# Asking for the long filter's tables after the first conditioning weights have landed

**Trace summary.** How to read it: one execution, slowest core, us unless ns; L and a number is a source line. 1 busy time by engine, 2 the same in 40 slices (tenths; PEclk the granted TensorE clock), 3 DMA queues, 4 the chain that set the end, 5 groups by cost and what they waited for, 6 DMA issues and landing times.

```text
span 2302.4 us, 20223 instructions
## 1 busy us (share of the span) xinstructions
PE 2053.8 (89%) x7285; PEld 961.8 (42%) x7285; DVE 669.2 (29%) x1759; ACT 425.7 (18%) x885; POOL 584.4 (25%) x605
## 2 busy tenths in 40 slices
PE   5999999989889999999999778977779999878784
PEld 2664544444444444444444234433434444323231
DVE  4224220243372222222121254145451111111105
ACT  2210011330101112111112111044212212111111
POOL 2000000000003445545455100000014555455531
PEclk9999999999989999999999889988889999999997
DMA  9325312250327999999999854252258999999995
GB/s 323 140 73 207 112 54 73 74 207 21 158 95 260 339 378 419 404 409 397 387 387 387 311 226 159 115 202 90 104 210 311 390 396 402 375 418 414 402 399 219
DMA packets 137367, 601.44 MB, mean 261 GB/s; under 512 B 23561, under 2 KB 24372, under 8 KB 84080
## 3 DMA queue, kind: packets, MB, share of 16 engines
q0 software_dynamic: 86912, 478.15, 52.4%
q1 hardware_dynamic: 46992, 118.57, 13.9%
q10 hardware_dynamic: 3360, 3.37, 0.5%
HBM read 580.41 MB, written 62.39 MB: 279 GB/s over the span
## 4 chain that ended last, share of the span: by engine, by line
PE 72%; DMA 16%; DVE 8%; ACT 2%; issue 2%; POOL 0%; DVEq 0%; SPq 0%; POOLq 0%; ACTq 0%
PE ps L838 51%; DMA arena<-in_exp_w_up,arena 13%; PE ps L1121 9%; PE ps L1138 4%; PE ps L1236 3%; PE ps L865 3%; PE ps L845 2%; DMA arena<-y_rows 1%; DMA arena<-in_w_ada 1%; DMA arena<-in_da_w_in 1%; DVE arena L2032 1%; DVE arena L2352 1%; ACT arena L1443 0%; ACT arena L1384 0%; PE ps L1204 0%
## 5 line engine op out<-in xcount | busy, mean ns | idle before, releaser
L838 PE MATMUL ps<-arena 128*128 128x512 f32 (+5 forms) x3282 | 1354.5, 574 | 57.4 <-DMA arena<-in_hy_freq 13.2
L838 PEld LDWEIGHTS ps<-arena 128*128 128x128 f32 (+2 forms) x3282 | 627.7, 206 | 670.4 <-issue 599.2
L1121 PE MATMUL ps<-arena 128*64 128x512 f32 x1216 | 291.6, 635 | 57.1 <-DMA arena<-in_exp_w_up,arena 57.1
L2225 DVE SCALAR_TENSOR_TENSOR arena<-ps,arena 128x256 f32<-128x256 f32 x90 | 60.4, 671 | 636.8 <-ACT arena L1611 636.8
L2398 POOL DMA_INDIRECT arena<-in_exp_w_gate,arena x122 | 123.5, 1013 | 400.9 <-PE ps L1121 199.8
L2446 POOL DMA_DIRECT2D h_rows<-arena x6 | 3.2, 539 | 806.1 <-DVE arena L1766 806.1
L1121 PEld LDWEIGHTS ps<-arena 128*64 128x64 f32 x1216 | 98.8, 145 | 225.6 <-issue 225.6
L1443 ACT ACTIVATE arena<-ps 128x512 f32<-128x512 f32 (+3 forms) x185 | 98.7, 546 | 447.2 <-PE ps L838 266.1
L845 PE MATMUL ps<-arena 128*128 128x128 f32 x535 | 96.2, 296 | 70.6 <-DVE arena L2341 19.8
L1611 ACT ACTIVATE arena<-ps 128x256 f32<-128x256 f32 x90 | 34.8, 387 | 668.8 <-PE ps L1121 337.6
L2218 DVE COPY arena<-ps 128x512 f32<-128x512 f32 x90 | 62.2, 691 | 305.4 <-PE ps L838 179.3
(11 more groups left out here) (230 smaller groups left out, 936.0 us busy)
## 6 DMA issues: line engine op xcount, KB each, us to landing
arena<-in_w_ada SPq DMA_DIRECT2D x24, 2048.0 KB, 8.9
arena<-y_rows POOLq DMA_DIRECT2D x24, 1024.0 KB, 8.2
arena<-in_ab_w_in SPq DMA_DIRECT2D x9, 2048.0 KB, 9.9
y_rows<-arena POOLq DMA_DIRECT2D x3, 4096.0 KB, 19.5
arena<-in_da_w_in SPq DMA_DIRECT2D x6, 2048.0 KB, 20.8
arena<-in_ab_w_out SPq DMA_DIRECT2D x3, 2048.0 KB, 8.0
arena<-in_exp_w_gate SPq DMA_DIRECT2D x6, 1024.0 KB, 20.0
arena<-in_exp_w_up SPq DMA_DIRECT2D x6, 1024.0 KB, 21.9
```

The source lines that it names most:

```text
L838: mm = nc.tensor.matmul(dst, l, r, start=(i == 0), stop=(i == last))
L1121: mm = nc.tensor.matmul(dst[j * HALF_SLOTS:(j + 1) * HALF_SLOTS, :], x[:, c * P + j * HALF_SLOTS:c * P + (j + 1) * HALF_SLOTS], w[j][:, :, ...
L2225: V.scalar_tensor_tensor(out=act_chunks(act[:, i, :]), in0=pairs_of(ps[:, 2 + i, ED:2 * ED]), scalar=slot_w[:, v:v + 1], in1=pairs_of(gsil ...
```

**Old kernel.**

| what | value |
|---|---|
| median of 3 runs | 2302.11 us |
| lowest and highest | 2298.4 and 2302.49 us |
| the profiled execution, its own time | 2304.27 us |
| its span | 2302.4 us |
| TensorE busy | 2053.8 us (89%) |
| TensorE's mean granted clock | 0.947 |
| DMA engines, 0 to 24 us | 7.12 MB, 297 GB/s |
| DMA engines, 24 to 32 us | 3.09 MB, 387 GB/s |

**Computes.**

```python
mod_x = jax.nn.silu(c) @ w_ada[i] + b_ada[i]
mod_c = jax.nn.silu(c_ctx) @ w_ada[i] + b_ada[i]
hx = rmsnorm(x, norm_mix[i]) * (1.0 + sx[1]) + sx[0]
hc = rmsnorm(ctx, norm_mix[i]) * (1.0 + sc[1]) + sc[0]
...
def hyena_filters(L, w1, b1, f1, w2, b2, f2, w3):
    ...
    h = jnp.sin(f1 * (z @ w1 + b1))
    h = jnp.sin(f2 * (h @ w2 + b2))
    h = (h @ w3).astype(F32)
    window = jnp.exp(-t_norm[:, None] * deltas[None, :])
    return h.reshape(L, HY_ORDER, 2, HY_WIDTH) * window[:, None, None, :]

def bidir_long_conv(u, h_fwd, h_bwd, skip):
    ...
    U = jnp.fft.rfft(uf, n=2 * L, axis=1)
    Hf = jnp.fft.rfft(hc, axis=0)
    y = jnp.fft.irfft(U * Hf[None], n=2 * L, axis=1)[:, :L]
```

**Change tried.** GpSimd waits, after the small filter operands and before the four tables, until the first block of conditioning weights has landed (`first["ada_0a"]` is block 0 of the stream). Nothing else is changed: the same transfers, on the same queues.

```diff
@@ -2555,6 +2555,7 @@
                     pool.dma_start(dst, src).then_inc(s, 16)
 
             load(filter_loads, filter_in)
+            wait_dense(pool, first["ada_0a"])
             load(taps_loads, taps_in)
             wait_dense(pool, first["u"])
             load(moe_loads, moe_in)
```

**Predicted.** The first 57 us were taken as a transfer-fed chain ordered by TensorE, with DMA engines full; 4.7 us earlier less about 1.1 us waiting keeps 3.6, shifting the rest about 3.5: 2302.1 - 3.5 = 2298.6 us, range 2294.5 to 2303.

**Effect.** The kernel needs nearly the same time, 0.26% less.

With the wait the kernel took 2294.73 us (median of 12 runs, 2290.61 to 2299.71), against 2300.6 us for the kernel before (12 runs beside them, 2296.45 to 2305.11). The ratio is 0.9974, with an interval of 0.9965 to 0.9982: 5.9 us, or 0.26%, faster. The forecast was 2298.6 us, a gain of 3.5 us, and "within 0.2%" as the likeliest class. It had started from 2302.1 us, the median of three runs of the kernel before; 1.5 of the 3.9 us between 2298.6 and 2294.73 are that start, and the measured time lies only 0.2 us inside the range that was given (2294.5 to 2303).

A forecast was written before the change was run, and what follows sets the result against it.

The forecast's parts named there:

- within 0.2%: Whole kernel: the forecast class of a time within 0.2% of before, chance 0.67, against 0.28 for faster and 0.05 for slower.
- The first block lands 4.8 us earlier: Kernel start: 1.84 MB moved behind the first in_w_ada block, at 387 GB/s; block at about 19 us, TensorE 4.7 us earlier.
- The token rows are ready from 24.5 us on, so nothing is gained or lost there: After TensorE's first conditioning product (5.7 us): the token rows it turns are ready from about 24.5 us, so nothing is lost.
- The third block can't land earlier than at 34.0 us, so 3.6 us are kept: Third conditioning block: lands near 34.0 us as before; its product, otherwise at 32.9, waits about 1.1 us, keeping 3.6 us.
- Tables in time: Four tables before the filter products: asked for near 19 us, landing near 31, wanted near 38, so no wait.
- The rest is shifted by the same amount: Filter products, VectorE's part and all behind: shifted by about 3.5 us, carried to the end with TensorE work at 89%.
- The way to the other side: Second and third blocks land 4.8 us late behind the tables; gain lost, pause with falling clock adds 3 us: 2305 us.

**Why the prediction was right in direction and too small.**

The main cause of the measured 5.9 us: with the four tables (1.84 MB) asked for behind the first conditioning block, TensorE reaches the transform of the filter 5.17 us earlier (51.50 against 56.67), the products behind it lose 1.2 us less at half clock, and of the 6.35 us that are there at 240.7 us the medians show 5.9 at the end. What sets the 5.17 us is the landing of the third block, for which TensorE now waits 1.45 us. With the tables asked for behind the second block, that wait was gone, the transform came at 50.12 and the kernel took 2293.81 us. With them behind the third, the tables themselves were late, the transform came at 61.42 and the kernel took 2303.06 us. For five places of the tables (all behind the second block; all behind the first, the change; the last filter weight in front; the other three in front; all behind the third block) a block of 64 products near 240 us was shifted by -7.5, -6.4, -4.9, -4.7 and +2.1 us against before, and the shift lies each time inside the interval of the measured ratio (-5.8, -6.0, -4.6, -2.1 and +4.4 us by its middle). That is a coarse check: an interval is 4 to 6 us wide, and with the other three tables in front the shift lies at its edge.

Point by point:

- *The first block lands 4.8 us earlier.* It was 7.9 us (15.71 against 23.62 at the first product). This term was mis-sized: all 1.84 MB were priced at 387 GB/s. It didn't enter the total, as the third block's landing cuts the gain off further on. With the last filter weight (512 KB, to 64 partitions) alone back in front, the first product came 3.2 us later and the engines moved 224 GB/s at a share of 1.01. With the other three tables (1.3 MB, all but the 4 KB skip row to 128 partitions) back in front it came 3.6 us later, at 407 GB/s in the same stage. Together that is 6.7 of the 7.9 us. The other 1.2 us are open; part can be spread, for in the three kernels with all tables behind a block the first product began at 15.71, 16.28 and 15.83 us, with nothing different ahead of it. The stages in which the trace of before falls to 299, 196 and 272 GB/s at a full share (10 to 16 us) were there to be read: they moved 0.79 MB less than 387 GB/s would have, which is 2.0 of the missing 3.1 us. The Trainium skill, "SBUF — State Buffer", section "Door 1: The DMA port swizzle", says that partitions 0 to 63 reach only 8 of the 16 ports into SBUF; by that rule a transfer to 64 partitions runs at half the rate. The trace agrees in direction, 224 against 387 GB/s with other queues beside it; no run here spread this table over 128 partitions, so the reason stays a likely one.
- *The token rows are ready from 24.5 us on, so nothing is gained or lost there.* They were ready from 22.5 us: the small filter operands shared the engines with the tables too, and TensorE got them at 11.29 instead of 13.23 us. Through the sine, the squares and the rows this moved the turns to 22.58. From the start of the turns to the third product TensorE needs 8.3 us (29.26 to 37.58 before). With rows at 24.5 us it would have come there at about 32.8 instead of waiting for 32.41, so this step was worth some 0.4 us.
- *The third block can't land earlier than at 34.0 us, so 3.6 us are kept.* This is the term of the sum that was mis-sized: the block landed at 32.3 us, and 5.2 us were kept. The mechanism is right: TensorE waits for this block (1.45 us, 1.1 forecast), and it limits the gain, as the tables behind the second block show by taking that wait away. Wrong was that it could land no earlier than in the kernel before. In the kernel before it was asked for at 3.73 us and landed 30.7 us later, at 34.4 and not at 34.0, so it came 2.2 us earlier. Two things were different. The engines moved more at the start: from 6 to 16 us the kernel before moved 311, 258, 299, 196 and 272 GB/s by stages of 2 us, the changed one 367, 248, 401, 371 and 385. That is 0.87 MB more, of which the tables' new place gives back 0.44 MB at 20 to 24 us; the 0.43 MB left are 1.1 us at 387 GB/s. And fewer bytes had gone by when the block landed, 10.83 MB against 11.14, the difference being on SyncE's queue; that is 0.8 us. Why the rate is higher over the whole, and not only shifted with the slow table, no run here shows.
- *Tables in time.* Right: landed at 28.2 us, wanted at 36.27. With the wait put behind the third block they landed at 39.4, and this step would have failed.
- *The rest is shifted by the same amount.* Right in the main, but for 1.2 us: TensorE idles 3.05 us ahead of the transform in both kernels, its clock falls from 2.4 to 1.2 GHz (granted 0.51 from 55 to 62 us before, 0.51 from 51.0 to 54.5 after), and the 72 products behind took 33.80 and 32.62 us, against 31.17 us with the clock at 1.00. That last is the kernel with the tables behind the third block, with a pause of 1.24 us. In the three other variants with the pause of 3.05 us they took 32.81, 33.50 and 33.56 us. The 1.2 us are there in the two traces, but five kernels with the same pause spread over just that much, so it stays open whether the change brings them in every execution; the sum that was forecast had no term for it.
- *The way to the other side: the tables take most of the engines' turns, the later blocks land late, a pause and a fallen clock follow, 2305 us.* It didn't happen to the change. What did come two blocks further was late tables, not late blocks: with the wait behind the third block TensorE stood 4.66 us, the clock fell to 0.51, and the kernel took 2303.06 us.

So the sum that was forecast as 3.5 us came out as 5.2 to the transform, by a third block that landed 1.7 us ahead of the forecast 34.0, and as 6.35 behind it, by the 1.2 us at the lower clock. The class "within 0.2%" was given the largest chance and was missed by that: 0.26%, with an interval of 0.18 to 0.35%.

**What to carry to other kernels.**

At the start of this kernel the transfers that are asked for first decide when TensorE can begin; a table that is wanted 20 us later should not share the engines with the first operand. Price what is moved away by the rate that the trace shows in its own stage, not by the best rate, and look first for full DMA engines that move few GB/s. Then find the next transfer on the chain: the gain ends there, and a wait that holds a table back for too long costs the pause and then the clock, here 4.7 us and 8.4 us, of which some came back later. One block earlier there was no such cost, but the last table landed only 0.2 us before it was wanted.

**What the runs showed of the hardware.**

- One table of 512 KB to 64 partitions brings all queues together to 219 to 229 GB/s for about 3 us in each of three kernels (10.5 to 13.5 us before and with that table alone in front, 24 to 27 with the other three in front), with the DMA share at 0.95 to 1.04; it slows what shares the engines with it and not only itself. In the three other kernels the dip goes with this table as well, each time about 5 us behind its issue: 239 GB/s at 20.5 to 23.5 us in the changed one, 232 at 26.5 to 29.5 with all tables behind the second block, and 218 at 31.5 to 34.5 behind the third, from which these 2 us are (last two numbers: DMA share, GB/s):

```profile
32.00:34.00 2.00, 2.00 (x12) 0.46 (x8) 0.00 (x0) 0.00 (x0) 0.00 (x0) 1.00 0.96 209
```

- Between 17 and 20 us of the kernel before, GpSimd's queue (q0, the tables) and SyncE's (q1, the conditioning blocks) shared the engines' time nearly evenly, by the queues' view of that stage (packets, MB, share):

```profile
q0 software_dynamic: 128, 0.66, 54.2%
q1 hardware_dynamic: 258, 0.53, 47.3%
```
   The Trainium skill, "DMA: Bandwidth & Descriptors", section "Queues, rings and completion order", says that each DMA engine takes turns between the queues that have work for it; by that rule late tables are not behind the blocks but beside them, and the trace agrees.
- The same 3.05 us of idle TensorE cost from 1.4 to 2.6 us of lower clock in five kernels (72 products in 32.62 to 33.80 us, against 31.17 at the full clock), so a difference of a microsecond behind a pause says little of a change.
